# One query product of tile 0 and its key scores: computed ahead of the loop over experts, or within its first steps

## The chip, the cores and the metric

The kernel runs on one core of one Trainium2 chip. The metric is the device time of one execution in microseconds (us), the median of several runs. A core has five engines that run their own instruction lists and meet only at semaphores: TensorE (PE in the profile; its weight loads stand apart as PEld), VectorE (DVE), ScalarE (ACT), GpSimd (POOL) and SyncE (SP). Sixteen DMA engines move data between HBM and the on-chip memory SBUF. Matrix products land in PSUM, which has eight banks.

## The reference

One decoder layer over 256 tokens of width 1024. A mixer (a state-space group and an attention group) comes first, then a layer norm, then the part that most of the time goes to, a retrieval over 16,384 one-neuron experts:

```python
q = (xt @ w_query).reshape(T, PEER_HEADS, 2, PEER_KEY_DIM // 2)      # T 256, 8 heads, 2 x 128
s = jnp.einsum('thcd,hckd->thck', q, sub_keys)                       # 2 x 128 key scores of each head
s_top, i_top = lax.top_k(s, PEER_TOPK)                               # 16 of each half
cand = s_top[:, :, 0, :, None] + s_top[:, :, 1, None, :]             # 16 x 16 pairs
g_s, g_pos = lax.top_k(cand, PEER_TOPK)                              # 16 experts of each token and head
...
h = gelu(einsum('td,thkd->thk', xb, expert_u[e_idx]))
y = einsum('thk,thkd->td', softmax(g_s) * h, expert_v[e_idx])
```

So each token takes 8 x 16 = 128 experts, and of each expert a row of 1024 numbers of u and one of 1024 numbers of v. Everything is float32.

## The kernel before

**Tiles and steps.** The 256 tokens are two tiles of 128, one token on each partition. The loop over experts has 256 steps g: steps 0 to 127 are tile 0 and the rest tile 1. Sixteen steps in a row belong to one head, counted u = 0 to 15 over both tiles; step k of head u handles the k-th expert of every token of the tile.

**One step g** goes through four engines. POOL issues an indirect DMA (L2163) that fetches row eidx of in_uv for each of the 128 tokens, 1 MB in all, into one of 8 slots of SBUF (10 slots from step 160 on; the tiles that hold slots are named late, ring and wring). DVE multiplies the u half of the slot with the tokens and sums (L2044, called the dot below). ACT then runs three short activations (all recorded at L1260): Gelu of the dot, a multiplication with the gate, and a 64-column diagonal matrix from the result. PE adds the v half, weighted by this diagonal, to the sum in PSUM (`weighted`, L1209, eight records of 64x512); at its end it counts up row_used. POOL may fetch step g + 8 into the same slot once row_used has come to g + 1. Step 0 has in addition the product of the tokens with the factor ALPHA, also L1209 (ps<-x_sb,late).

**Work beside the steps.** All other work of tile 1 (attention, output projection, norms) and the queries of the heads to come are laid among the steps by a table written out by hand, `step_tables`. An entry `put(engine, k, what, ...)` means that this engine does `what` right after its own part of step k, in the order in which the entries were put. The entries that matter here, with the step they stand at:

- DVE `choose`, u, part: the 15 parts of the choice of head u's experts (L1797 to L1847). For u = 2 part 0 stands at step 9: `choice_step(2, 0)` is 16 * 2 - 23. Part 0 waits until ACT has copied that head's key scores from PSUM to SBUF (tile s_all).
- ACT `soft` of u = 1 at step 5, `gate_squares` and `compressed` (an Exp) at step 9, `gate_root` at step 12, `exps` of pair m at steps 10, 16, 23 and so on; each of these but gate_squares needs another activation table than Gelu, so that two ACT_TABLE_LOAD stand around it.
- PE `compressed` at step 4 (L1050), which DVE reads at step 8 (`compressed`, L1562 tmp<-ps,cst and L1909), and `scores` of pair m at steps 5, 11, 18 and so on (L1079 and L1082), which DVE reads at steps 9, 15, 22 (`maxima`, L1934).

**Queries.** Tile 0 has eight query products, one for each head: `query_part` (L989, 32 records) multiplies the tokens with a weight piece; ACT copies the result (`query_copy`); `key_scores` (L1012, 4 records) multiplies it with the keys; ACT copies that to s_all (`key_scores_copy`). Products 0 and 1 stand ahead of the loop in any case. The constant EARLY tells how many do; the others are put into the table by `queries`, each in two halves of 16 records:

```python
for n, k in enumerate((14, 26, 38, 47, 79)):
    queries(0, EARLY + n, k, 1, 3)
```

where `queries(i, n, k, 1, 3)` puts the halves on PE at steps k and k + 1, the copy on ACT at k + 4, the key scores on PE at k + 5 and their copy on ACT at k + 8. With EARLY = 3 product 2 (of head 2) stands ahead of the loop, behind the two gate products of tile 1 (`late_gate`, `first_gate`, L788 and L797), whose results ACT passes through Silu; its key scores follow on PE, and the copy of these on ACT stands at step 0.

Among the other conditions at the loop's start, POOL holds gathers 4 and 6 until the products L788 and L797 are done with the memory that they land in.

Of the kernel before, what the change touches and what calls it, by code (L numbers as in the profile page):

```python
# [83 lines left out]

KEPT = (1, 2, 3)

EARLY = 3
SLOT_ORDER = [0, 1, 2, 3, 6, 7, 4, 5]
LENT_SLOT = 7
LENT = (52, 93)  # L90
# [3 lines left out]
def step_tables():  # L94
# [3 lines left out]
    def put(eng, k, what, *n):  # L98
        at[eng][k].append((what, *n))
# [3 lines left out]
            put("dve", choice_step(u, part), "choose", u, part)  # L103
        put("act", choice_step(u, 8) + 1, "soft", u)

    put("act", 0, "s", 0, EARLY - 1)
    for part, step in enumerate((8, 10, 14)):
        put("dve", step, "late_norm", part)
    put("act", 9, "gate_squares")
# [7 lines left out]
    for m in range(NU[1] // 2):  # L117
        k = 5 + 20 * m // 3
# [14 lines left out]
        put("pe", k + copy + 1, "s", i, n)  # L133
        put("act", k + 2 * copy + 1, "s", i, n)

    for n, k in enumerate((14, 26, 38, 47, 79)):
        queries(0, EARLY + n, k, 1, 3)
    put("pe", 57, "mT", 0)
    put("dve", 60, "mT", 0)
# [183 lines left out]
def layer(nc, x, xT, wts, conv, prm, normw, posT, w2, ln, skT, uv, const, out):  # L323
# [8 lines left out]
    with ctx:  # L332
# [271 lines left out]
        def await_taken(eng, *name):  # L604
            b, n = J[name]
            eng.wait_ge(free[b], n + 1)
# [148 lines left out]
        def _(pe):  # L755
# [220 lines left out]
            def query_part(i, n, part, parts):  # L976
                first_piece, first, heads = QUERIES[i][n]
                if part == 0:
                    if i:
                        for half in range(2):  # L980
                            await_taken(pe, "hT", i, half)
                    query[0] = query_weights(i, first_piece)
                    query[1] = await_free(pe, "q", i, n)
                w, o = query
                blocks = 2 * heads // parts
                for c in range(part * blocks, (part + 1) * blocks):
                    at = c % 2 * P
                    for k in range(KD):
                        last = mm(o[:, c * P:(c + 1) * P], w[:, first + c // 2, k, at:at + P], hTails[i][:, k, :], start=k == 0, stop=k == KD - 1)  # L989
                if part == parts - 1:  # L990
                    filled(last, "q", i, n)
# [14 lines left out]
            def key_scores(i, n):  # L1006
                piece, first, heads = QUERIES[i][n]
                pe.wait_ge(sk_here, 16)
                await_taken(pe, "q", i, n)
                o = await_free(pe, "s", i, n)  # L1010
                for c in range(2 * heads):
                    last = mm(o[:, c * NKEY:(c + 1) * NKEY], qpTs[i][n][:, c, :], sk[:, 4 * piece + 2 * first + c, :], start=True, stop=True)  # L1012
                filled(last, "s", i, n)
# [184 lines left out]
            late_gate(1)  # L1198
            key_scores(0, 1)
            first_gate(1)  # L1200
            for n in range(2, EARLY):
                query_part(0, n, 0, 1)
                key_scores(0, n)

            def quadrants(o, factor, values, start, stop):
                for t in range(2):
# [49 lines left out]
        def _(act):  # L1256
# [165 lines left out]
            def query_copy(i, n):  # L1422
                o = await_full(act, "q", i, n)
                blocks = 2 * QUERIES[i][n][2]
                taken(f(qpTs[i][n][:, 0:blocks, :], o[:, 0:blocks * P].rearrange("p (h t) -> p h t", h=blocks), ACT.Copy), "q", i, n)
# [7 lines left out]
            def key_scores_copy(i, n):  # L1433
                piece, first, heads = QUERIES[i][n]
                o = await_full(act, "s", i, n)
                place_of = (i * PH + sum(group[2] for group in QUERIES[i][:n])) * 2 * NKEY
                taken(f(s_all[:, place_of:place_of + heads * 256], o[:, 0:heads * 256], ACT.Copy), "s", i, n)
# [58 lines left out]
            for g in range(NG):  # L1496
                o = await_full(act, "z", g, 1)
                taken(f(z_gates[:, g * 512:(g + 1) * 512], o, ACT.Silu), "z", g, 1)
            for n in range(2, EARLY):
                query_copy(0, n)  # L1500
                if n < EARLY - 1:
                    key_scores_copy(0, n)
            act.wait_ge(halves_ready, 4)
            for g in range(NT * STEPS):
                u, k = g // TOPK, g % TOPK
# [715 lines left out]
```

## Time and profile before

| | |
|---|---|
| time of the runs | 913.88 us median of 3 (913.46 to 914.13) |
| the profiled execution | 916.07 us, of which the span from the first to the last instruction is 914.2 us |
| mean clock of TensorE | 0.84 of full speed |
| busy in the span | PE 735.0, DVE 596.1, ACT 411.9, POOL 304.7 us |
| moved by DMA | 332.21 MB, of which 268.45 MB by the gathers' queue |

All times of the rows below are us from the span's start. A row of a timeline gives start, length, engine, line, operation, what is written and read, and the number of records; in brackets stands how long the engine was idle before and whose end it waited for. The granted clock of TensorE (PEclk) is 1.00 at 2.4 GHz and 0.50 at 1.2 GHz.

### The profile page before, as it was taken

The numbers are of one execution on the slowest core, as the hardware profiler recorded it, in microseconds if no ns is written. First come the engines' busy times: TensorE is split into PE (matmuls) and PEld (weight loads), VectorE is DVE, ScalarE is ACT, GpSimd is POOL, SyncE is SP. The second block draws the span as 40 slices with busy tenths as digits, with TensorE's granted clock in tenths as the row PEclk, the third lists the DMA queues.
The fourth block names the chain that finished last, engine by engine and source line by source line (L and its number), as shares of the span: only waits on it lengthen the run. The fifth ranks groups of instructions, "written<-read, shape, count | busy, mean of one in ns | idle before, by whom it ended". The sixth has DMA issues, their size and how long they took to land.

```text
span 914.2 us, 11720 instructions
## 1 busy us (share of the span) xinstructions
PE 735.0 (80%) x4014; PEld 337.8 (37%) x4016; DVE 596.1 (65%) x1406; ACT 411.9 (45%) x1173; POOL 304.7 (33%) x304
## 2 busy tenths in 40 slices
PE   7999999999959889797797687867666676666664
PEld 6886665656514445342143241413211111101110
DVE  1622861647998878675769576787767666667545
ACT  1144314533588676643344435554343434434333
POOL 0010023002436454523245344344434334344330
PEclk9999999999979799999597878877867656667776
DMA  7633644759999999999999999999999999999993
GB/s 277 251 139 137 223 187 191 312 197 381 385 413 420 398 396 419 422 422 421 416 420 421 422 421 420 420 420 421 421 421 420 422 419 423 420 420 422 421 420 131
DMA packets 47342, 332.21 MB, mean 363 GB/s; under 512 B 6161, under 2 KB 6193, under 8 KB 10545
## 3 DMA queue, kind: packets, MB, share of 16 engines
q0 software_dynamic: 37152, 268.45, 71.0%
q1 hardware_dynamic: 10130, 63.01, 17.8%
q8 instruction: 32, 0.52, 0.2%
q14 instruction: 28, 0.23, 0.1%
HBM read 330.37 MB, written 1.06 MB: 363 GB/s over the span
## 4 chain that ended last, share of the span: by engine, by line
PE 42%; DMA 38%; DVE 10%; ACT 6%; issue 3%; POOL 1%; DVEq 0%; SPq 0%; ACTq 0%; POOLq 0%
DMA late<-in_uv,eidx 22%; DMA ring<-in_uv,eidx 9%; PE ps L1209 9%; DMA wring<-in_uv,eidx 7%; PE ps L781 6%; PE ps L805 6%; PE ps L989 5%; ACT late L1260 3%; PE ps L929 3%; DVE late L2044 3%; PE ps L953 2%; DVE ring L2044 2%; ACT L1260 2%; PE ps L788 2%; PE ps L797 2%
## 5 line engine op out<-in xcount | busy, mean ns | idle before, releaser
L1260 ACT ACTIVATE late<-late 128x1 f32<-128x1 f32 (+3 forms) x787 | 222.3, 285 | 328.6 <-DVE late L2044 306.7
L1209 PE MATMUL ps<-late 64*64 64x512 f32 x976 | 168.4, 780 | 67.6 <-ACT late L1260 67.4
L1209 PE MATMUL ps<-ring,late 64*64 64x512 f32 x912 | 158.7, 784 | 76.4 <-ACT late L1260 76.4
L2044 DVE CUSTOM_DVE_ANT_0 late<-late,x_sb 128x1024 f32<-128x1024 f32 x122 | 149.3, 1224 | 81.9 <-DMA late<-in_uv,eidx 80.9
L2163 POOL DMA_INDIRECT late<-in_uv,eidx x120 | 136.1, 1134 | 176.5 <-PE ps L1209 165.4
L2044 DVE CUSTOM_DVE_ANT_0 ring<-ring,x_sb 128x1024 f32<-128x1024 f32 x114 | 139.5, 1224 | 79.9 <-DMA ring<-in_uv,eidx 79.1
L2163 POOL DMA_INDIRECT ring<-in_uv,eidx x114 | 123.3, 1081 | 173.6 <-PE ps L1209 155.7
L1209 PEld LDWEIGHTS ps<-late 64*64 64x64 f32 x976 | 32.4, 158 | 180.5 <-ACT late L1260 164.5
L1260 ACT ACT_TABLE_LOAD x69 | 88.5, 1283 | 18.8 <-PE ps L781 11.0
L1209 PEld LDWEIGHTS ps<-ring,late 64*64 64x64 f32 x912 | 29.7, 157 | 172.9 <-ACT late L1260 159.7
L1260 ACT ACTIVATE tmp<-ps 128x512 f32<-128x512 f32 (+4 forms) x77 | 37.5, 494 | 66.1 <-PE ps L781 41.2
L781 PE MATMUL ps<-tmp,wring 128*128 128x256 f32 x256 | 58.0, 391 | 4.7 <-DMA wring<-in_wts 4.7
L805 PE MATMUL ps<-wring,tmp 128*128 128x347 f32 (+3 forms) x192 | 57.7, 458 | 0.0
L781 PEld LDWEIGHTS ps<-tmp,wring 128*128 128x128 f32 x256 | 50.3, 197 | 12.0 <-DMA tmp<-in_xT 4.7
L1209 PE MATMUL ps<-wring,late 64*64 64x512 f32 x160 | 34.4, 946 | 17.7 <-ACT late L1260 17.6
L989 PEld LDWEIGHTS ps<-tmp,wring 128*128 128x128 f32 x352 | 41.4, 195 | 10.7 <-issue 10.7
L989 PE MATMUL ps<-tmp,wring 128*128 128x128 f32 x352 | 43.7, 282 | 0.0
L805 PEld LDWEIGHTS ps<-wring,tmp 128*128 128x128 f32 x192 | 36.1, 189 | 20.0 <-issue 0.5
L1260 ACT ACTIVATE late<-ps 128x512 f32<-128x512 f32 (+5 forms) x27 | 12.8, 497 | 55.9 <-PE ps L805 40.1
L2044 DVE CUSTOM_DVE_ANT_0 wring<-wring,x_sb 128x1024 f32<-128x1024 f32 x20 | 24.6, 1228 | 16.8 <-DMA wring<-in_uv,eidx 16.8
L929 PE MATMUL ps<-wring,late 128*128 128x512 f32 x64 | 29.9, 602 | 0.0
L1562 DVE TENSOR_TENSOR late<-late 128x256 f32<-128x256 f32 (+3 forms) x52 | 20.4, 419 | 14.2 <-ACT late L1260 14.1
(281 smaller groups left out, 796.0 us busy)
## 6 DMA issues: line engine op xcount, KB each, us to landing
wring<-in_wts SPq DMA_DIRECT2D x12, 2048.0 KB, 7.5
kT<-in_wts SPq DMA_DIRECT2D x4, 1024.0 KB
ring<-in_wts SPq DMA_DIRECT2D x3, 1024.0 KB, 10.5
wring<-in_wts SPq DMA_DIRECT2D x2, 1428.0 KB, 5.8
wring<-in_wts SPq DMA_DIRECT2D x2, 1388.0 KB, 6.4
ring<-decay_sums SPq DMA_DIRECT2D x2, 1024.0 KB, 5.7
ring<-in_wts SPq DMA_DIRECT2D x1, 2048.0 KB, 7.2
wkeep<-in_wts SPq DMA_DIRECT2D x1, 2048.0 KB, 13.0
```

Of the source, the lines that this page charges most:

```text
L781: last = mm(o[:, 0:T], w[:, c % 4, k, :], xT_sb[:, k, :], start=k == 0, stop=k == KD - 1)
L788: last = mm(o, xT_sb[:, k, i * P:(i + 1) * P], wz[:, k, :], start=k == 0, stop=k == KD - 1)
L797: last = mm(o, xT_sb[:, k, i * P:(i + 1) * P], w[:, k, :], start=k == 0, stop=k == KD - 1)
L805: last = mm(o[:, 0:width], xT_sb[:, k, i * P:(i + 1) * P], w[:, k, :], start=k == 0, stop=k == KD - 1)
L929: last = mm(mix[half], mixTs[0][n][:, c, :], mix[2][:, c, half * 512:(half + 1) * 512], start=n % 2 + c == 0, stop=n % 2 + c == 4, skip_gr ...
L953: last = mm(mix[half], mixTs[1][n][:, c, :], weights, start=n % 2 + c == 0, stop=n % 2 + c == 4, skip_group_check=True)
L989: last = mm(o[:, c * P:(c + 1) * P], w[:, first + c // 2, k, at:at + P], hTails[i][:, k, :], start=k == 0, stop=k == KD - 1)
L1209: last = mm(o[t][n * HD:(n + 1) * HD, :], factor[tokens, :], values[tokens, n * 512:(n + 1) * 512], start=start, stop=stop, skip_group_che ...
L1260: return nc.scalar.activation(out, in_, func, **kw)
L1562: return V.tensor_tensor(out, a, b, op)
L2044: V.tensor_tensor_reduce(out=u_row, in0=u_row, in1=h_sb[:, i, :], scale=1.0, scalar=0.0, op0=ALU.mult, op1=ALU.add, accum_out=hdot[:, e, k ...
L2163: G.indirect_dma_start(row(slots[g]), None, uv, bass.IndirectOffsetOnAxis(eidx[:, u % 2, k:k + 1], 0)).then_inc(row_here[slots[g]], 16)
```

## The change

EARLY becomes 2, and the tuple of the tile 0 queries gets a 1 in front. So product 2 leaves its place ahead of the loop; its halves stand on PE behind steps 1 and 2, its copy on ACT behind step 5, its key scores on PE behind step 6, and their copy on ACT behind step 9. The other products stay at their steps. Product 2 now uses PSUM bank 3 for both results (2 and 3 before) and the SBUF place in tile late that the later products use.

```diff
-EARLY = 3
+EARLY = 2
@@ step_tables
-    put("act", 0, "s", 0, EARLY - 1)
@@ step_tables
-    for n, k in enumerate((14, 26, 38, 47, 79)):
+    for n, k in enumerate((1, 14, 26, 38, 47, 79)):
         queries(0, EARLY + n, k, 1, 3)
@@ TensorE's program, ahead of the loop
             key_scores(0, 1)
             first_gate(1)
-            for n in range(2, EARLY):
-                query_part(0, n, 0, 1)
-                key_scores(0, n)
@@ ScalarE's program, ahead of the loop
                 taken(f(z_gates[:, g * 512:(g + 1) * 512], o, ACT.Silu), "z", g, 1)
-            for n in range(2, EARLY):
-                query_copy(0, n)
-                if n < EARLY - 1:
-                    key_scores_copy(0, n)
```

**TensorE at the loop's start, before.** In this listing `ps<-ring,tmp` is the last gate product, `ps<-tmp,wring` the query product and `ps<-sk,tmp` its key scores; `ps<-x_sb,late` opens step 0, and four of the products `64x512` are one weighted sum (the profile records each product of the program twice).

```order
L797 MATMUL ps<-ring,tmp 128x512 x8
L989 MATMUL ps<-tmp,wring 128x128 x16
L1012 MATMUL ps<-sk,tmp 128x128 x2
L1209 MATMUL ps<-x_sb,late 64x512 x4
L1209 MATMUL ps<-late 64x512 x16
L1209 MATMUL ps<-ring,late 64x512 x4
L1050 MATMUL ps<-tmp 128x30 x8
```

The same place with the change (lines are four or one lower from here on).

```order
L796 MATMUL ps<-ring,tmp 128x512 x8
L1205 MATMUL ps<-x_sb,late 64x512 x4
L1205 MATMUL ps<-late 64x512 x8
L988 MATMUL ps<-tmp,wring 128x128 x8
L1205 MATMUL ps<-late 64x512 x4
L988 MATMUL ps<-tmp,wring 128x128 x8
L1205 MATMUL ps<-late 64x512 x4
L1205 MATMUL ps<-ring,late 64x512 x4
L1049 MATMUL ps<-tmp 128x30 x8
```

The query product and its scores no longer part the gate product from the loop; the two halves stand behind the sums of steps 1 and 2.

**ScalarE at step 9, before.** `tmp,st<-s_all` are the two squares of `gate_squares`, `tmp<-tmp 128x240` is the Exp of `compressed`; the last row opens step 10.

```order
L1260 ACTIVATE tmp,st<-s_all 128x512 [waits y_ready]
L1260 ACTIVATE tmp,st<-s_all 128x512
L1260 ACT_TABLE_LOAD
L1260 ACTIVATE tmp<-tmp 128x240 [waits cm_ready]
L1260 ACT_TABLE_LOAD
L1260 ACTIVATE late<-late 128x1 [waits dot_done]
```

With the change.

```order
L1256 ACTIVATE tmp,st<-s_all 128x512 [waits y_ready]
L1256 ACTIVATE tmp,st<-s_all 128x512
L1256 ACT_TABLE_LOAD
L1256 ACTIVATE tmp<-tmp 128x240 [waits cm_ready]
L1256 ACTIVATE s_all<-ps 128x256 [waits bank3_full]
L1256 ACT_TABLE_LOAD
L1256 ACTIVATE late<-late 128x1 [waits dot_done]
```

The copy of head 2's key scores, which stood at step 0, is now the last item of step 9.

**VectorE at steps 8 to 10, with the change.** Its rows are the same as before, in the same order. `row_here` is the arrival of a gather and opens a step; bank 3 is where the key scores now lie, so that `bank3_free` at MAX is ACT's copy of them.

```order
L1554 TENSOR_TENSOR tmp<-ps,cst 128x240 [waits bank2_full]
L1901 TENSOR_REDUCE cst<-tmp 128x16 [waits bank2_free]
L1554 TENSOR_TENSOR tmp<-tmp,cst 128x240 [waits dve_step]
L2036 ISA late<-late,x_sb 128x1024 [waits row_here1]
L2036 ISA late 128x1
L1789 MAX late<-s_all 128x8 [waits bank3_free]
L1790 MAX_INDEX topi<-late,s_all 128x8 [waits choose_step]
L1926 TENSOR_REDUCE nmx<-ps 128x4 [waits bank1_full,bank0_full,choose_step]
L2036 ISA late<-late,x_sb 128x1024 [waits row_here2]
```

Nothing moved on this engine; what moved is the work that its MAX at step 9 waits for.

## Rows read from the trace of the kernel before

**Rows 1.** Windows of the span: busy us of each engine, granted clock, DMA share, GB/s
```profile
245.00:255.00 10.00, 10.00 (x86) 4.17 (x78) 8.66 (x22) 8.06 (x24) 7.13 (x7) 1.00 0.86 318
...
300.00:316.00 16.00, 15.57 (x85) 7.99 (x86) 13.70 (x36) 9.38 (x30) 6.41 (x5) 0.68 1.01 418
316.00:326.00 10.00, 10.00 (x79) 4.81 (x78) 8.20 (x18) 8.44 (x20) 4.99 (x6) 1.00 0.93 318
326.00:400.00 74.00, 63.91 (x442) 32.72 (x439) 57.97 (x136) 47.39 (x142) 33.87 (x29) 0.93 1.01 421
...
500.00:600.00 100.00, 77.16 (x514) 35.48 (x512) 67.87 (x165) 45.24 (x133) 42.41 (x40) 0.85 1.01 421
```

**Rows 2.** Timeline of ScalarE, 238 to 262 us: start, length, operation
```profile
238.75 1.08 ACT L1260 ACTIVATE tmp<-ps 128x512 f32<-128x512 f32 x2
240.96 0.38 ACT L1260 ACTIVATE tmp<-ps 128x256 f32<-128x256 f32 x1 [1.13 <-PE ps L989]
241.36 1.28 ACT L1260 ACT_TABLE_LOAD   x1
...
243.53 0.36 ACT L1260 ACTIVATE s_all<-ps 128x256 f32<-128x256 f32 x1
...
257.31 0.61 ACT L1260 ACTIVATE tmp<-s_all 128x512 f32<-128x512 f32 x1
...
258.64 1.28 ACT L1260 ACT_TABLE_LOAD   x1
259.94 0.40 ACT L1260 ACTIVATE tmp<-tmp 128x240 f32<-128x240 f32 x1
...
261.65 0.91 ACT L1260 ACTIVATE late<-late 128x1 f32<-128x1 f32 x3
```

**Rows 3.** Timeline of TensorE, 237 to 302 us
```profile
237.19 3.73 PE L989 MATMUL ps<-tmp,wring 128*128 128x128 f32 x32
...
242.05 1.09 PE L1209 MATMUL ps<-x_sb,late 64*64 64x512 f32 x8
243.68 3.87 PE L1209 MATMUL ps<-late 64*64 64x512 f32 x32 [0.53 <-ACT late L1260]
...
248.34 1.97 PE L1050 MATMUL ps<-tmp 128*128 128x30 f32 x16
...
257.46 1.09 PE L1209 MATMUL ps<-late 64*64 64x512 f32 x8 [2.01 <-ACT late L1260]
262.62 1.98 PE L1209 MATMUL ps<-late 64*64 64x512 f32 x8 [4.07 <-ACT late L1260]
...
300.43 1.99 PE L1209 MATMUL ps<-late 64*64 64x512 f32 x8 [2.97 <-ACT late L1260]
```

**Rows 4.** Windows of TensorE alone: busy, granted clock, DMA share, GB/s
```profile
259.00:262.50 3.50, 0.00 (x0) 0.50 1.00 424
...
300.00:310.00 10.00, 9.57 (x38) 0.50 1.02 421
...
334.00:337.50 3.50, 3.50 (x17) 0.51 1.01 426
```

**Rows 5.** Timeline of VectorE, 253 to 262 us
```profile
253.83 0.40 DVE L1562 TENSOR_TENSOR tmp<-ps,cst 128x240 f32<-128x240 f32 x1
...
255.23 1.23 DVE L2044 CUSTOM_DVE_ANT_0 late<-late,x_sb 128x1024 f32<-128x1024 f32 x1
256.38 0.29 DVE L1797 MAX8 late<-s_all 128x8 f32<-128x128 f32 x1
...
257.10 1.22 DVE L1934 TENSOR_REDUCE nmx<-ps 128x4 f32<-128x1024 f32 x1
259.13 1.23 DVE L2044 CUSTOM_DVE_ANT_0 late<-late,x_sb 128x1024 f32<-128x1024 f32 x1 [0.81 <-DMA late<-in_uv,eidx]
...
261.62 1.22 DVE L2044 CUSTOM_DVE_ANT_0 late<-late,x_sb 128x1024 f32<-128x1024 f32 x1 [0.46 <-DMA late<-in_uv,eidx]
```

**Rows 6.** Waits of VectorE, 262 to 297 us: total, times, longest
```profile
DVE late L2044 <- DMA late<-in_uv,eidx: 1.4, 2, 1.0
DVE coef L1937 <- ACT tmp L1260: 1.1, 1, 1.1
```

**Rows 7.** The gathers (L2163) of 200 to 330 us, issue to landing
```profile
DMA to landing us min/median/max: 6.3/10.5/17.7
```

## Prediction

> **What bounds the kernel now.** I read the windows first. From 326 us on the DMA engines are full: 421 GB/s in 326 to 400 and the same 421 in 500 to 600 [rows 1]. From there the end is set by how many gathers are left, 1 MB each, some 2.5 us each; engines can be late by a little without any harm. What counts is therefore how early the stream of gathers gets through its beginning. Between the first gathers and 326 us it runs short twice: in 245 to 255 it moves 318 GB/s, and in 316 to 326 again 318 [rows 1]. Against 421 each costs 10 x (1 - 318/421) = 2.4 us. Between the two it is full (418 in 300 to 316).
>
> The first shortage is that of the loop's start: slots come free only once the first weighted sums are done. The second one is made by engines. The reader is to see in the rows that from 262 us on VectorE has hardly any slack (in 35 us it waits for DMA 1.4 us in two waits, and 1.1 us for ScalarE [rows 6]), that TensorE then waits 2.97 us for ScalarE until 300.43 [rows 3], and that it is busy 15.57 of 16 us and then 10.00 of 10 us up to 326 [rows 1], with the clock at 0.50 in 300 to 310 [rows 4]. So one line of engine work without gaps leads from about step 10 to the weighted sums around 316 us, whose slots the stream is then missing. An engine that is late at step 10 makes the second shortage longer by as much, and that is time at the end. An earlier start of the loop only counts if it also gets through step 9.
>
> **What is taken away ahead of the loop.** The product (3.73 us of TensorE) and its copy (0.38, after a wait of 1.13) stand before ScalarE's table load at 241.36 [rows 2, 3]. Without them ScalarE goes from Silu (ends 239.83) straight to the load, and the first diagonal is ready 1.13 + 0.38 = 1.5 us earlier, at about 242.1 where the first sum began at 243.68. The copy of the scores at step 0 (0.36) goes too, so steps 1 to 5 are 1.8 us early on ScalarE. The first gather behind a sum can then be issued 1.5 us earlier, and the first shortage loses up to 1.5 of its 2.4 us.
>
> **TensorE's clock.** The gate product ends near 237.2, the product with ALPHA takes 1.09 [rows 3], and then TensorE has nothing to do until 242.1: some 3.7 us. The rows show what follows such a gap: after a sum of 1.09 us with 2.01 us idle ahead of it and 4.07 behind, the clock is 0.50 in 259 to 262.5, and the next sum takes 1.98 us in place of 1.09 [rows 3, 4]; likewise after 2.97 us, at 300.43. I take it that the clock falls to 1.2 GHz here too. How long it stays low differs: 300 to 310 in one place, but only the 3.5 us of 334 to 337.5 in another, where sums stood back to back as they do here [rows 4]. I take the short one, and keep 10 us and none as the ends. The Trainium skill (TensorE: Matmul & The Clock Gate, "HAM oscillation") says that a TensorE which waits between groups of products starts every group at the low clock. The rows agree, and by that rule moving the filler out of the gap speaks against this change; the difference is priced below from rows.
>
> **What is put into the first steps, TensorE.** By step 4 TensorE has to do five sums (3.87 / 4 = 0.97 each, 4.8), the two halves (3.73) and the compressed scores (1.97), 10.5 us [rows 3]. From 242.1 that ends at 252.6 at full clock. With 3.4 us at the low clock, which do 1.7 us of work, it ends at 254.3; with 10 us low, at 257.6. VectorE takes these scores up at step 8, at 253.83 before [rows 5], from where to the next dot it is 1.4 us. So the dot of step 9 (255.23 before) stands at 254.1 at best (1.1 early; the landing and VectorE's own work allow no more), at 255.7 with the short low clock (0.4 late), and at 259 with the long one (3.8 late). Gathers 10 and on are issued 0.4 to 4 us later than before, since the halves stand between the sums; the gathers ahead of them cover most of that, and I count for the first shortage a gain of about 1 us. As shown below this gain isn't seen at the end.
>
> **The new wait, step 9.** This is the largest term. Before, VectorE took up part 0 of head 2's choice right behind the dot of step 9, at 256.38, for 0.72 us, then the maxima to 258.3, and waited 0.81 for gather 10 [rows 5]. Now part 0 waits for the copy of the scores, and this stands last in ScalarE's step 9: behind its three activations, the two squares from 257.31, a table load of 1.28 and the Exp that ends at 260.34 [rows 2]. With the copy (0.36) that is 260.7. VectorE then has part 0 (0.72) and the maxima (1.14 until the next can start) left: the dot of step 10 starts at 262.6 in place of 259.13, 3.4 us late. Queued behind the waiting instruction are the maxima, on which ScalarE's exps at step 10 wait, and all later dots; ScalarE loads the Gelu table only when the dot of step 10 is done, so the sum of step 10 (262.62) is late by the same. Of this the 0.46 us that the dot of step 11 waited for its gather [rows 5] is taken up: 3.0 us stay. To this comes the shift of the dot of step 9: -1.1, +0.4 or +3.8. A part of the short low clock's 0.4 is inside the roundings of these starts; I take +0.1. Sum at step 11: 1.9 at full clock, **3.1** with the short low clock, 6.8 with the long.
>
> **What hides it, and how far.** VectorE has the 1.4 us of waits for gathers in 262 to 297 [rows 6], of which 0.46 may be the one I have already used and the other comes at the very end; its wait for ScalarE moves along. The slots: a gather needs at least 6.3 us from issue to landing [rows 7], and its median is 10.5, so gathers issued 3 us later still land in time up to about 310 us and the stream stays full. At 316 this cover is gone. I therefore carry 3.1 us whole to 316, where the shortage grows by it and by the 1 us that the stream had gained. The other costs are nothing: ScalarE has the same two copies and the same table loads, SP's and POOL's lists are unchanged, all later products keep their steps, and the weights of product 2 are in place long before.
>
> Sum: span 914.2 + 3.1 = 917.3. The profiled execution took 916.07 where the median of the runs is 913.88, 2.2 less; against the median the same 3.1 gives **917.0 us**.
>
> **Rivals.**
> 1. The step 9 wait is there, but the low clock stays for longer at the start, as in 300 to 310 [rows 4]. The compressed scores are late, and 4.5 to 6.8 us reach the end: 918.4 to 920.7.
> 2. TensorE's clock doesn't fall at 242. Then 1.9 us: 915.8. The 4.07 us of idle that led to 0.50 speak against it.
> 3. The later low clock falls differently. What is lost at 1.2 GHz in 300 to 310, 9.57 us of work at half speed [rows 4], is worth 4.8 us at full clock. With everything 3 us later the clock may stay low there for a shorter time. If it is a third shorter, a third of that comes back: 3.1 - 1.6 = 1.5, 915.4, which is no change that can be told.
> 4. The other side: the clock doesn't fall at 300 at all. The line of engine work then gains 4.8 and loses 3.1; the second shortage goes from 2.4 to 0.7 us, the stream keeps its 1 us of the first: 1.7 to 2.5 us faster, 911.4 to 912.2. This decides at a wait of TensorE before 300.43 of below about 2 us (the 2.01 ahead of 257.46 was still followed by a sum of 1.09 us); it is 2.97 now [rows 3], and its cause, two table loads around the exps, doesn't change.
> 5. The change does less than it says, since slack that I don't see takes the 3 us up: 913.9, or with the 1 us kept 912.9. For it speaks that DMA is full for most of the time; against it the missing slack in rows 6 and the shortage at 316.
>
> **How the numbers follow.** A tenth of a per cent is 0.9 us; a measurement of this kernel tells about 0.2%, 1.8 us, from no change. Chances: the forecast 0.48 (915.8 to 918.3); rival 1 0.12; rival 2 0.08; rival 3 0.14; rival 4 0.07; rival 5 0.11. Slower by over 0.2% (above 915.7) is the forecast, rival 1 and most of rival 2: 0.65. Faster by over 0.2% is rival 4 and a little of 5: 0.10. The rest is 0.25. The range goes from 912.8, the gaining side of rival 5, to 919.3, within rival 1, which leaves out about 0.07 and 0.08.
>
> **What would show it.** Right: the first L1209 sum at about 242.1; PEclk 0.50 somewhere in 241 to 246; a VectorE wait of 3 to 4.5 us on ScalarE's s_all ahead of MAX8 (L1789) at step 9; the dot of step 10 near 262.7; TensorE's sum after its wait near 300 some 3 us later, 303 to 304; GB/s in 245 to 255 above 318, and in 316 to 330 a longer shortage; 421 behind it. Wrong: if the MAX8 wait is there but the sum at 300 isn't late, the slack was misread (rival 5); if it is late and DMA is full in 316 to 326 all the same, the clock made it up (rivals 3 and 4). If the wait itself is missing or short, ScalarE reached its step 9 much earlier than I think, and the forecast's main term is wrong.

## The result, and the profile after

Over seven runs the changed kernel took **919.38 us** in the median (916.35 to 920.37); the kernel before took 914.13 us in the seven runs beside it (913.46 to 916.07). The ratio is 1.0053, with a 95% interval of 1.0043 to 1.0064: 4.8 us slower, between 3.9 and 5.9. The prediction was 917.0, 3.1 slower, within 912.8 to 919.3. The sign and the mechanism hold, and the size forecast is smaller than the measured one. The ratio on the 913.88 us that the prediction started from gives 918.7, inside the range; the median itself lies 0.1 us above its top. The profiled run took 919.93 us with a span of 918.0. That of before took 916.07, 1.9 us more than the median of its seven; so the spans of the two traces differ by 3.8 us, where the medians differ by 5.3 and the ratio says 4.8. What the two traces show side by side has to come to 3.8.

A word on comparing starts. The profiled run of after reaches the place behind the z products on TensorE at 237.59 us where before reached it at 237.19 [rows 3]. That is 0.40 us of difference from before anything was changed. I call this instant the anchor, and where I say "late" of a later start I have taken the difference of the anchors off.

TensorE of the kernel after, timeline (start, length, line, operation, in brackets the wait ahead of it and on whom):

```profile
237.59 1.09 PE L1205 MATMUL ps<-x_sb,late 64*64 64x512 f32 x8
242.47 3.60 PE L1205 MATMUL ps<-late 64*64 64x512 f32 x16 [3.80 <-ACT late L1256]
246.00 2.05 PE L988 MATMUL ps<-tmp,wring 128*128 128x128 f32 x16
...
249.00 2.05 PE L988 MATMUL ps<-tmp,wring 128*128 128x128 f32 x16
...
252.86 1.97 PE L1049 MATMUL ps<-tmp 128*128 128x30 f32 x16
...
304.03 1.98 PE L1205 MATMUL ps<-late 64*64 64x512 f32 x8 [2.98 <-ACT late L1256]
```

and the granted clock around the first sum (windows: busy of each engine, clock, DMA share, GB/s):

```profile
242.00:243.00 1.00, 0.53 (x4) 0.22 (x8) 1.00 (x1) 0.90 (x5) 0.00 (x0) 0.81 1.00 418
243.00:246.00 3.00, 3.00 (x16) 0.53 (x9) 2.86 (x12) 2.77 (x12) 0.85 (x1) 0.50 1.01 415
246.00:247.00 1.00, 1.00 (x13) 1.00 (x10) 0.82 (x2) 0.84 (x3) 0.70 (x2) 0.98 1.13 344
```

TensorE stands idle for 3.80 us, starts its first sum 1.6 us earlier than before, and does it at 1.2 GHz: the first two sums, 16 records, take 3.60 us, where two sums took 1.95 in the kernels below that kept the clock up. The clock is back at about 246. (The Trainium skill, TensorE: Matmul & The Clock Gate, "HAM oscillation", has a TensorE that waits between groups of products start each at the low clock; this row agrees. Not every wait does it in this kernel: the sum behind 2.01 us of waiting, at 257.46, took 1.09 us [rows 3].)

VectorE, and ScalarE at its step 9:

```profile
254.87 0.41 DVE L1554 TENSOR_TENSOR tmp<-ps,cst 128x240 f32<-128x240 f32 x1 [1.11 <-PE ps L1049]
...
256.07 1.22 DVE L2036 CUSTOM_DVE_ANT_0 late<-late,x_sb 128x1024 f32<-128x1024 f32 x1
261.49 0.30 DVE L1789 MAX8 late<-s_all 128x8 f32<-128x128 f32 x1 [4.19 <-ACT s_all L1256]
...
263.36 1.22 DVE L2036 CUSTOM_DVE_ANT_0 late<-late,x_sb 128x1024 f32<-128x1024 f32 x1
...
265.29 1.22 DVE L2036 CUSTOM_DVE_ANT_0 late<-late,x_sb 128x1024 f32<-128x1024 f32 x1
```

```profile
257.33 0.91 ACT L1256 ACTIVATE late<-late 128x1 f32<-128x1 f32 x3 [2.04 <-DVE late L2036]
...
259.49 1.28 ACT L1256 ACT_TABLE_LOAD   x1
260.78 0.40 ACT L1256 ACTIVATE tmp<-tmp 128x240 f32<-128x240 f32 x1
261.09 0.37 ACT L1256 ACTIVATE s_all<-ps 128x256 f32<-128x256 f32 x1
```

The maxima (L1797 before, L1789 now) followed the dot product of step 9 at once, at 256.38 [rows 5]. Now VectorE stands still for 4.19 us until the copy of the scores, last in ScalarE's step, ends at 261.46. The dot of step 11 is 3.3 us late (265.29 - 237.59 against 261.62 - 237.19), and so is TensorE's sum after its wait near 300 (3.2).

The windows that answer to [rows 1]:

```profile
245.00:255.00 10.00, 10.00 (x84) 6.51 (x80) 8.05 (x20) 6.69 (x19) 5.84 (x5) 0.95 0.99 378
...
270.00:290.00 20.00, 17.55 (x114) 7.52 (x114) 18.33 (x48) 15.62 (x41) 8.90 (x7) 0.83 0.95 366
...
300.00:316.00 16.00, 13.02 (x75) 5.84 (x74) 13.58 (x37) 10.60 (x33) 5.80 (x5) 0.79 1.01 417
316.00:326.00 10.00, 10.00 (x80) 6.00 (x77) 8.74 (x23) 8.98 (x26) 5.89 (x4) 1.00 0.88 328
326.00:400.00 74.00, 62.55 (x440) 31.62 (x438) 56.52 (x128) 47.00 (x137) 33.60 (x28) 0.93 1.00 407
...
500.00:600.00 100.00, 80.06 (x540) 37.59 (x535) 68.34 (x166) 46.74 (x138) 43.23 (x40) 0.85 1.01 421
```

I turn each window into time lost against 421 GB/s, as the prediction did: length x (1 - GB/s / 421).

| stage (us) | before | after |
|---|---|---|
| 245 to 255 | 2.4 | 1.0 |
| 255 to 270 | 0 | 0.8 |
| 270 to 290 | 0.1 | 2.6 |
| 290 to 316 | 0.2 | 0.2 |
| 316 to 330 | 2.5 | 3.1 |
| 330 to 400 | 0 | 1.5 |
| sum | 5.2 | 9.2 |

The sums differ by 4.0 us, 4.4 with the 0.4 of the anchor, which is 0.6 more than the 3.8 by which the spans differ: a part of what is lost here comes back later. The dots of VectorE show where. Counted from step 0 and with the anchors made equal, the dot of after is late by

| step | 11 | 12 to 26 | 32 | 36 | 44 | 52 | 60 to 66 | 100 | 120 | 255 (the last) |
|---|---|---|---|---|---|---|---|---|---|---|
| time before (us) | 261.6 | 265 to 300 | 314 | 325 | 346 | 366 | 391 to 406 | 507 | 562 | 901.2 |
| late (us) | 3.3 | 3.2 | 2.4 | 1.9 | 2.7 | 2.0 | 4.1 | 4.0 | 3.2 | 3.2 |

The last dots, of before and then of after:

```profile
901.22 1.22 DVE L2044 CUSTOM_DVE_ANT_0 late<-late,x_sb 128x1024 f32<-128x1024 f32 x1
```

```profile
904.85 1.22 DVE L2036 CUSTOM_DVE_ANT_0 late<-late,x_sb 128x1024 f32<-128x1024 f32 x1
```

The early start gained its 1.4 us in 245 to 255. It was then lost in a place that the prediction had called full, 270 to 290. Another 1.5 us went at 350 to 400. GpSimd's list of gathers shows the former. Issues of before, then of after:

```profile
258.85 0.94 POOL L2163 DMA_INDIRECT late<-in_uv,eidx  x1 [0.35 <-PE ps L1209]
264.90 0.94 POOL L2163 DMA_INDIRECT late<-in_uv,eidx  x1 [5.12 <-PE ps L1209]
270.37 0.94 POOL L2163 DMA_INDIRECT late<-in_uv,eidx  x1 [4.53 <-PE ps L1209]
273.95 1.37 POOL L2163 DMA_INDIRECT ring<-in_uv,eidx  x1 [2.64 <-PE ps L1209]
```

```profile
262.82 0.94 POOL L2155 DMA_INDIRECT late<-in_uv,eidx  x1 [0.30 <-issue]
266.98 0.94 POOL L2155 DMA_INDIRECT late<-in_uv,eidx  x1 [3.22 <-PE ps L1205]
273.33 1.03 POOL L2155 DMA_INDIRECT late<-in_uv,eidx  x1 [5.42 <-PE ps L1205]
277.50 1.42 POOL L2155 DMA_INDIRECT ring<-in_uv,eidx  x1 [3.14 <-PE ps L1205]
```

From 264 on a gather waits for the slot that the last sum leaves, and the sums of steps 10 to 12 are late. Only two gathers (266.98, 273.33) are issued in the 14 us from 263 to 277, where 14 us of full stream take five or six of 2.5 us. Before issued four there (264.90, 270.37, 273.95 and 275.87) and stayed at 419 with what was queued; from 228 to 263 both had issued 16. Two gathers fewer are 5 us of the stream, of which 2.6 were lost.

### The profile page after: what moved, and what is told of

Same layout as the page of the kernel before. It is cut to its first block, busy times and chain, and to the rows that moved or that the text cites. A ratio compares the mean times of both kernels' runs of the same rounds, so it can differ in the third digit from the quotient of the medians.

```text
span 918.0 us, 11720 instructions
## 1 busy us (share of the span) xinstructions
PE 736.1 (80%) x4014; PEld 337.4 (37%) x4016; DVE 596.4 (65%) x1406; ACT 412.2 (45%) x1173; POOL 303.2 (33%) x304
## 4 chain that ended last, share of the span: by engine, by line
PE 43%; DMA 38%; DVE 10%; ACT 5%; issue 3%; POOL 1%; DVEq 0%; SPq 0%; ACTq 0%; POOLq 0%
DMA late<-in_uv,eidx 27%; DMA ring<-in_uv,eidx 11%; PE ps L1205 10%; PE ps L780 6%; PE ps L804 6%; PE ps L988 5%; DVE late L2036 3%; PE ps L928 3%; ACT late L1256 3%; PE ps L952 2%; DVE ring L2036 2%; PE ps L796 1%; PE ps L787 1%; ACT L1256 1%; ACT tmp L1256 1%
## 5 line engine op out<-in xcount | busy, mean ns | idle before, releaser
L1205 PE MATMUL ps<-ring,late 64*64 64x512 f32 x912 | 161.7, 796 | 79.5 <-ACT late L1256 79.5
L1205 PE MATMUL ps<-late 64*64 64x512 f32 x976 | 165.3, 767 | 70.8 <-ACT late L1256 70.6
```

What stands on the lines that cost most here:

```text
L1205: last = mm(o[t][n * HD:(n + 1) * HD, :], factor[tokens, :], values[tokens, n * 512:(n + 1) * 512], start=start, stop=stop, skip_group_che ...
```

## The experiments

Two theories stood against each other at first. Theory 1, that of the prediction: VectorE's wait at step 9 carries the loss. Theory 2: the loss comes from TensorE's front, the gap, the low clock and the products between the first sums. Ratios are against the kernel before, run beside each group of four kernels: its median was 914.31 us beside the first four, 914.23 beside the next and 914.28 beside the last.

### The copy moved alone, on the kernel before

```diff
-    put("act", 0, "s", 0, EARLY - 1)
...
     put("act", 9, "compressed")
+    put("act", 9, "s", 0, EARLY - 1)
```

> The kernel before with one edit: ScalarE copies the key scores of head 2 at the end of its step 9 in place of step 0; the query product stays ahead of the loop. Theory 1 (the new wait of VectorE at step 9 carries the loss): VectorE waits about 3.9 us ahead of the MAX8 of step 9, the dot of step 10 starts at about 262.6 in place of 259.1, the sum of step 24 some 3 us later than 300.4, and the time is 3.0 us above that of before, about 917. Theory 2 (the low clock at the start and the product between the first sums carry it): within 1 us of before. Theory 3 (what the changed kernel lost in 372 to 384 us, behind a low clock at 356, is a matter of where the clock falls): 1.5 to 2 us more or less than theory 1 says.

Measured: 918.84 us (917.87 to 920.48), ratio 1.0050 (1.0035 to 1.0065). VectorE:

```profile
254.50 1.22 DVE L2044 CUSTOM_DVE_ANT_0 late<-late,x_sb 128x1024 f32<-128x1024 f32 x1
259.92 0.29 DVE L1797 MAX8 late<-s_all 128x8 f32<-128x128 f32 x1 [4.19 <-ACT s_all L1260]
...
261.78 1.22 DVE L2044 CUSTOM_DVE_ANT_0 late<-late,x_sb 128x1024 f32<-128x1024 f32 x1
...
263.71 1.22 DVE L2044 CUSTOM_DVE_ANT_0 late<-late,x_sb 128x1024 f32<-128x1024 f32 x1
```

The same wait of 4.19 us stands ahead of the maxima, with TensorE's front as it was, and nearly the whole loss is there: 4.6 us by the ratio, more than the 3.0 that theory 1 named. The expectation's theory 3 allowed 1.5 to 2 us more by where the clock falls; what the traces say of that is told below, with the stretch from 326 on. The wait alone is enough for the loss.

### The choice one step later, on the kernel after

```diff
         return part // 2
+    if u == 2:
+        return TOPK * u - 22 + part
```

> The changed kernel with one edit: all 15 parts of head 2's choice stand one step later on VectorE (10 to 24 in place of 9 to 23), so that nothing on VectorE's step 9 waits for the copy of the scores; the query product stays within the first steps. Theory 1: no VectorE wait of over 1 us at steps 9 and 10 on tile s_all, the dot of step 10 at about 259, ScalarE's step 10 about 1 us later than before the change, and the time 2.5 to 4 us below that of the changed kernel, 915 to 916.5. Theory 2: no more than 1 us below the changed kernel, 918.5 or more.

Measured: 914.85 us (911.97 to 916.44), ratio 1.0002 (0.9991 to 1.0013). VectorE does the dot of step 10 first and then waits only 1.78 us (the exps of that choice, on ScalarE, move by a step with it):

```profile
258.12 1.22 DVE L2038 CUSTOM_DVE_ANT_0 late<-late,x_sb 128x1024 f32<-128x1024 f32 x1
...
261.13 0.29 DVE L1791 MAX8 late<-s_all 128x8 f32<-128x128 f32 x1 [1.78 <-ACT s_all L1258]
```

With the low clock and the interleaved products still in it, the kernel is back at the time of before. (It has the early start too, and a wait of 1.78 us where the expectation wanted none above 1.) Together the two decide for theory 1 as the main term.

### Filler in the gap, on the kernel after

The kernel computes an additional product that nobody reads, 32 products of 128x128 as the moved one has.

```diff
             first_gate(1)
+            spare = query_weights(0, 1)
+            await_free(pe, "sc", 1)
+            for c in range(2):
+                for k in range(KD):
+                    mm(ps[:, 2, c * P:(c + 1) * P], spare[:, 0, k, c * P:(c + 1) * P], hTails[0][:, k, :], start=k == 0, stop=k == KD - 1)
```

> The changed kernel with one edit: TensorE computes a product of 32 records into a free PSUM bank ahead of the product with ALPHA, whose result nobody reads, so that it isn't idle for 3.8 us and should keep the clock at 1.00. Theory 1: the compressed scores are ready about 1.7 us earlier, the dot of step 9 at 254.5 to 255, and as the wait of step 9 stays, the time falls by 1 to 1.3 us below the changed kernel, about 918. Theory 2: it falls by 3 us or more, to 916 or less.

Measured: 917.89 us (917.62 to 919.06), ratio 1.0037 (1.0024 to 1.0051). TensorE:

```profile
236.38 3.73 PE L1204 MATMUL ps<-tmp,wring 128*128 128x128 f32 x32
240.04 1.09 PE L1210 MATMUL ps<-x_sb,late 64*64 64x512 f32 x8
241.36 1.95 PE L1210 MATMUL ps<-late 64*64 64x512 f32 x16 [0.23 <-ACT late L1261]
```

The clock stays at 1.00, the two sums take 1.95 us, and the dot of step 11 is 2.4 us late instead of 3.3. At the end the filler is worth 1.5 us by the medians (919.38 to 917.89), though the two intervals overlap (1.0043 to 1.0064 and 1.0024 to 1.0051).

### Both together

> The changed kernel with both edits, the choice of head 2 one step later and the product that nobody reads. Theory 1: no wait at step 9 and no low clock at the start, so the start of the loop 1.5 us ahead is left over less the copy at step 9: 913 to 914.5, about the kernel before or up to 1 us below it. Theory 3: 1.5 to 2 us to either side by where the clock falls later.

Measured: 913.72 us (912.12 to 914.80), ratio 0.9989 (0.9979 to 0.9999). Against the kernel with the choice moved alone the filler gives 1.1 us. So the low clock costs about 1.1 to 1.5 us by the medians, with the long wait and without it, as if the two terms added up. Here too the intervals overlap. In the traces the filler makes the dot of step 11 earlier behind the anchor by 0.9 us in the first pair and by 1.9 in this one (25.48 and 23.58).

### The copy earlier in ScalarE's step 9, on the kernel before

As the first kernel, with the copy at the head of step 9's list, or between its squares and its table load.

```diff
+    put("act", 9, "s", 0, EARLY - 1)
     put("act", 9, "gate_squares")
```

> As the run with the wait alone (the kernel before with ScalarE's copy of head 2's key scores in its step 9), but the copy is the first item of the step, ahead of the two squares, the table load and the Exp, whose 3 us no longer stand between. If the time follows the length of the wait: VectorE waits some 1.3 us, of which 0.8 is the time that it waited for gather 10 anyway and 0.46 that for gather 11, and the time is within 0.5 us of before, some 914.5. If any new wait at that place costs several us (by upset order or by the clock), 917 or more, as with the long wait.

> The same with the copy behind the two squares and ahead of the table load and the Exp. If the time follows the length of the wait: it is 2.6 us, the dot of step 10 is 1.8 us late, 1.3 stay, and the time is 1.3 to 2 us above before, 915.5 to 916.5 (with the excess over the wait that the long wait showed, 4.5 measured for 3.0 carried, 2.0). Otherwise as the long wait, 918 to 919.

Measured: first in the list 914.87 us (912.86 to 916.53), ratio 1.0004 (0.9994 to 1.0013); in the middle 915.12 us (913.60 to 917.98), ratio 1.0011 (1.0002 to 1.0021). The waits are 1.25 and 2.47 us; the first line is of the former kernel, the second of the latter:

```profile
257.20 0.30 DVE L1797 MAX8 late<-s_all 128x8 f32<-128x128 f32 x1 [1.25 <-ACT s_all L1260]
```

```profile
257.73 0.29 DVE L1797 MAX8 late<-s_all 128x8 f32<-128x128 f32 x1 [2.47 <-ACT s_all L1260]
```

A wait of 2.47 us costs 1.0, less than expected, and one of 1.25 nothing that can be told, where 4.19 cost 4.6. The early part of a wait is taken up, by the 0.81 and 0.46 us that VectorE waited for its gathers [rows 5].

### The product left in the gap, its scores moved

The kernel before, with the third product on TensorE ahead of the loop as it was, its copy at ScalarE's step 1 and its scores at TensorE's step 3 and ScalarE's step 5.

```diff
-    put("act", 0, "s", 0, EARLY - 1)
+    put("act", 1, "q", 0, EARLY - 1)
+    put("pe", 3, "s", 0, EARLY - 1)
+    put("act", 5, "s", 0, EARLY - 1)
...
-                key_scores(0, n)
...
-            for n in range(2, EARLY):
-                query_copy(0, n)
-                if n < EARLY - 1:
-                    key_scores_copy(0, n)
```

The table of PSUM banks is changed to fit (the scores' bank is given out with those of the loop).

> A version meant to be better: the kernel before, whose query product of head 2 stays on TensorE ahead of the loop, where it fills the time in which ScalarE does Silu and loads its table; only the two copies on ScalarE and the key scores move into the loop (ScalarE's copy of the product to step 1, the key scores on TensorE to step 3, their copy to step 5), four steps ahead of the choice. Theory 1 (what costs is the wait of step 9, then the low clock at the start): neither is there, the first sum comes at about 242.1 in place of 243.68, and the loop's first ten steps run up to 1.5 us ahead: 912.5 to 913.5. If the gain of the first sum doesn't reach step 24 (VectorE's step 10 waits for gather 10 in the kernel before), no change, 914.

Measured: 913.18 us (912.04 to 915.25), ratio 0.9990 (0.9981 to 0.9999).

```profile
236.81 3.73 PE L991 MATMUL ps<-tmp,wring 128*128 128x128 f32 x32
240.48 1.09 PE L1210 MATMUL ps<-x_sb,late 64*64 64x512 f32 x8
241.80 3.39 PE L1210 MATMUL ps<-late 64*64 64x512 f32 x28 [0.23 <-ACT late L1261]
```

This has the gain of the change (the first sum 1.5 us earlier) without its two costs: TensorE's product fills its own gap, and the scores are there before VectorE asks.

### Both repairs, and the copy first

The kernel with both repairs, and the copy of the scores at the head of ScalarE's step 9.

> The run with both edits (choice of head 2 one step later, product that nobody reads ahead of the loop), and the copy of the scores first in ScalarE's step 9. There VectorE still waited 1.9 us for that copy at step 10; now this is 0 to 0.5. If every us of such a wait reaches the end, 1 to 1.5 us below that run's 913.7: 912.3 to 912.8. If it is hidden there by the gathers, the same as that run.

Measured: 913.28 us (911.34 to 916.28), ratio 0.9985 (0.9975 to 0.9995). The expectation had 912.3 to 912.8, or the same as the kernel with both repairs (913.72) if the wait was hidden there. VectorE's wait ahead of the maxima is gone in this trace, and the time is the same within the intervals: so the wait of 1.91 us that the kernel with both repairs had there cost nothing that can be told. Both this and the kernel above are ahead of before by about 0.1%, at the edge of what can be told.

### VectorE's delay without ScalarE

The three long waits cost more than they make step 11 late (4.6 for 2.5, 4.8 for 3.3, 3.4 for 2.4, all against the one trace of before). Is the surplus VectorE's or ScalarE's? These kernels are before with maxima that nobody reads in VectorE's list; nothing moves on another engine.

```diff
+    at["dve"][9].insert(0, ("pad", 13))
...
+                    elif what == "pad":
+                        for _ in range(n[0]):
+                            link(V.max(pad, cst[:, 0:P]))
...
+        pad = sb("pad", [P, 8])[:, :]
```

> The kernel before with 13 maxima of 128x128 that nobody reads (0.32 us each, one behind the other, 4.2 us) put into VectorE's list at step 9, ahead of head 2's choice. Nothing is moved on ScalarE or TensorE. VectorE's delay is as long as its wait of 4.2 us was in the kernel with the copy of the scores alone moved, which lost 4.5 us. Theory A (it is VectorE's delay that costs, whatever makes it): 918 to 919.5, ratio near 1.005, and again shortages in 255 to 316 and 350 to 400 besides a longer one at 316. Theory B (a part of the loss, 1 us or more, comes from ScalarE's changed order at step 9, a load and exps standing elsewhere): 917 or less, about 3 us of loss, as the sum on record said.

> The same with 20 maxima, 6.4 us of delay at step 9. If the loss grows one for one with the delay behind a cover of 1 to 1.5 us that the first part of it fills: 2.2 us more than with 13, 920 to 921.5. If the steep part between 2.5 us (1.0 lost) and 4.2 us (4.5 lost), 2 us for each, goes on: 922.5 to 924. If the loss between them was one jump (a product that finds the clock low instead of high) it stays at about 919.

> The same 13 maxima at step 72, near 420 us, where the DMA engines are full and VectorE waits for its gathers 19 us in 50. If only work ahead of the last shortage reaches the end: 914.2, no change (ratio 0.999 to 1.001). If a late slot costs the stream here too: up to 4 us slower, 918.

> The same 13 maxima at step 20, near 291 us, ahead of the shortage at 316 but behind the loop's start. If one line of engine work leads to 316 and the whole delay is handed on: the shortage of 316 to 330 grows from 2.5 to about 6 us and the time to 917.5 to 919. If the cover at step 20 is larger than at step 9 (slots filled further ahead): 914.5 to 916.

| kernel | us (lowest to highest) | ratio (95%) | above the one at step 72 |
|---|---|---|---|
| 4.2 us at step 9 | 920.26 (919.25 to 921.84) | 1.0061 (1.0044 to 1.0078) | 3.5 |
| 6.6 us at step 9 | 922.56 (922.03 to 923.19) | 1.0088 (1.0071 to 1.0105) | 5.8 |
| 4.2 us at step 72 | 916.74 (915.07 to 919.38) | 1.0029 (1.0017 to 1.0042) | 0 |
| 4.2 us at step 20 | 922.06 (920.92 to 923.45) | 1.0082 (1.0064 to 1.0100) | 5.3 |

(The 20 maxima of the second kernel took 6.55 us, not 6.4.) Taken as they stand, the first and the last lie above everything that was expected of them (at most 919.5 and 919). The second lies in the range of "the steep part goes on" (922.5 to 924), but it is only 2.3 us above the first for 2.3 us more of delay, where the steep part wanted 2 us for each. The delay at step 72 cost 2.5 us, where one of its two expectations was no change and the other up to 4 us. At its place nothing is lost. Here is VectorE of that kernel, and below the same dots of before:

```profile
427.56 4.24 DVE L2053 MAX8 pad<-cst 128x8 f32<-128x128 f32 x13
431.83 1.22 DVE L2046 CUSTOM_DVE_ANT_0 ring<-ring,x_sb 128x1024 f32<-128x1024 f32 x1
434.20 1.23 DVE L2046 CUSTOM_DVE_ANT_0 ring<-ring,x_sb 128x1024 f32<-128x1024 f32 x1 [0.34 <-DMA ring<-in_uv,eidx]
```

```profile
430.59 1.23 DVE L2044 CUSTOM_DVE_ANT_0 ring<-ring,x_sb 128x1024 f32<-128x1024 f32 x1 [3.39 <-DMA ring<-in_uv,eidx]
434.73 1.23 DVE L2044 CUSTOM_DVE_ANT_0 ring<-ring,x_sb 128x1024 f32<-128x1024 f32 x1 [2.12 <-DMA ring<-in_uv,eidx]
```

The 4.24 us go into waits for DMA of 3.39 and 2.12 us; one dot is late by 1.2 and the next waits for its gather again. The loss is elsewhere, in the rate of the full stream (window 500 to 800 of before, then of the kernel with the delay at step 72):

```profile
500.00:800.00 300.00, 216.29 (x1230) 68.66 (x1232) 209.16 (x515) 132.38 (x400) 122.00 (x120) 0.74 1.01 421
```

```profile
500.00:800.00 300.00, 212.86 (x1219) 66.77 (x1217) 208.19 (x511) 131.59 (x399) 121.11 (x121) 0.74 1.01 419
```

All four of these kernels move 419 GB/s there, and all ten others, before and after among them, 421. The dots say it more finely: from step 160 (664 us in before) to step 255 they take 237.37 to 237.51 us in the ten and 238.24 to 238.26 in the four, 0.84 us more. What the four have in common is the new tile of 32 bytes in a partition, which is allocated ahead of the tiles that hold the gathers' slots. The same rate over the 490 us from 420 to the end makes 1.7 us, the larger part of the loss of that kernel. So I read the others against it (last column). Then 4.2 us at step 9 cost 3.5, and the 2.3 us more cost 2.3, one for one. The dot of step 11 is 3.3 and 5.2 us late in them. The delay at step 20 cost 5.3, more than its length (TensorE's sum near 300 was late by 4.5 us in it), but its interval (5.8 to 9.1 us before the 2.5 are taken off) includes 4.2.

The surplus of the kernels with the moved copy isn't seen in the delay alone: 3.5 against 4.6. The intervals overlap (3.2 to 5.9 us for the copy alone), so theory B, a part of 1 us for ScalarE's order, is neither shown nor ruled out. Nor is the surplus itself sure. The kernels with the delay at steps 20 and 72 have the order of before up to step 11, and their dot of step 11 stands 24.43 and 23.44 us behind the anchor, where that of before stands at 24.43. Against the 23.44 the three long waits are 1.0 us later still, and little of the surplus is left.

## Why the prediction was right, and where it was too small

**The early start: right.** The first sum stood at 242.47, which is 242.1 with the anchors made equal, as forecast.

**The clock: right.** It fell in a gap of 3.80 us and was low for about 3.5 us. Forecast were 3.7 and 3.4. The compressed scores ended at 254.83 (254.4; forecast 254.3) and the dot of step 9 began at 256.07 (255.7, as forecast).

**The new wait: right.** 4.19 us, within the 3 to 4.5 named; the dot of step 10 at 263.0 (forecast 262.6 to 262.7); 3.3 us late at step 11 where the sum said 3.1; the sum near 300 at 303.6, within 303 to 304. The first experiment shows that this wait alone is enough for nearly the whole loss, the second that the loss goes with it.

**The low clock's price: right.** Rival 2, the change at full clock, was put 1.2 us below the forecast. The filler kernel is that case. Its dot of step 9 is 0.9 us nearer to the anchor than that of after (253.97 - 236.38 against 256.07 - 237.59), that of step 11 too, and at the end the medians give 1.1 to 1.5 us, with intervals that overlap. The rounding of 0.4 to 0.1 us in the sum was wrong: the dot of step 9 is 0.4 us late against before, and 3.3 in place of 3.1 at step 11 is made by that.

**The cover between 255 and 316: wrong in place, nearly right in size.** The prediction had the stream stay full until about 310, because a gather needs 6.3 to 10.5 us and would land in time for its dot. Landing in time is not the same as a full stream. In 270 to 290 it moved 366 GB/s, since two gathers were issued in 14 us. Up to 330 the stages lose 7.7 us where before lost 5.2, and with the 0.4 of the anchor that is 2.9 us, near the 3.1 carried. But it was paid in 255 to 290 and hardly in 316 to 330 (3.1 against 2.5), so "316 to 330 a longer shortage" holds only by 0.6 us, and the 1.4 us gained at the start are inside this sum.

**"Full from 326 on": wrong, but it isn't what the forecast lacks.** 326 to 400 moved 407 GB/s instead of 421; 1.5 us were lost in 350 to 400. It goes with TensorE's clock. The fourteen traces fall into two groups:

| traces | time at 1.2 GHz in 326 to 366, from the mean clock | GB/s in 350 to 400 |
|---|---|---|
| after, copy moved alone, filler, both repairs and copy first, delay at step 72 | 6.8, 6.8, 10.2, 6.8, 6.8 us | 408, 408, 403, 408, 405 |
| the nine others, before among them | 3.4 us in eight, none in one | 419 to 421 |

In before and in after the stretch looks like this:

```profile
354.00:362.00 8.00, 8.00 (x61) 4.36 (x60) 6.99 (x15) 3.31 (x12) 2.18 (x3) 1.00 1.02 421
```

```profile
354.00:362.00 8.00, 7.59 (x30) 3.47 (x30) 6.84 (x15) 4.37 (x15) 1.17 (x1) 0.58 1.01 419
```

In after TensorE waits 2.56 us for ScalarE until 354.41, its clock falls, and a sum then takes 1.99 us instead of 1.09. The slot that these sums leave comes late, and the gather into it is issued only after the longest wait of this stretch:

```profile
363.89 0.94 POOL L2155 DMA_INDIRECT ring<-in_uv,eidx  x1 [6.83 <-PE ps L1205]
```

In 374 to 378 the stream moves 336 GB/s. The other four of the group have such a wait of 6.7 to 7.1 us behind their low clock as well. No experiment changed this alone, so it is read from traces and not shown by one. And it isn't a mark of the long wait: two of the five kernels have none (the copy first with both repairs, and the delay at step 72, whose order up to 427 us is that of before). What makes the low clock last 3.4 us in one trace and 6.8 in another of the same order stays **open**.

**The size: the traces give the 3.1, the medians more.** At the last dot, with the anchors made equal, after is 3.2 us behind before, which is what the sum carried. The 1.7 us between the 3.1 and the 4.8 of the ratio aren't in this pair of traces. The step that is in doubt is the one from the profiled execution to the median: "against the median the same 3.1" takes it that the change costs a usual execution what it costs this one, which was 2.2 us slower. One more trace speaks on this. The kernel with the delay at step 72 does the work of before up to there, and in its trace (915.84 us) the dots of steps 38 to 44 are 2.3 us earlier behind the anchor than in that of before, 1.0 of it at step 11 already. Its dot of step 10 didn't wait for gather 10, where before waited the 0.81 us that the prediction counted inside its 3.4. Against that trace the dot of step 11 of after is 4.3 us late (27.70 against 23.44). So the cover that the prediction took from one trace may be too large for a usual execution. It is argued from single traces, and the cause of the 1.7 us stays **open**; a residue of that size can't be shared out among stages when two traces of one order differ by 2.3.

**The rivals.** Rival 1 (918.4 to 920.7) covers the measured time, but not by its mechanism: it wanted a low clock of 10 us, and there were 3.5. Rivals 2 and 5 fall by the rows above. Rival 4 falls for this trace: the clock did fall near 300, behind the same wait (2.98 us) with the same slow sum (1.98). But its condition, a wait of below about 2 us, isn't what decides: in the kernel with the copy first in ScalarE's step the same sum followed a wait of 3.04 us, took 1.09 us, and the clock stayed at 1.00 from 290 to 328. (Rival 4's own sum, 1.7 us of the second shortage and 1.0 of the first, makes 2.7 us at the most, not 2.5.) The condition of rival 3 came true. A mean clock of 0.79 in 300 to 316 is 2 x 16 x 0.21 = 6.7 us at 1.2 GHz, where the 0.68 of before [rows 1] makes 10.2, a third less. The dots show that something of it came back, 3.2 us late at step 26 and 1.9 at step 36, and that it was gone again by step 60. TensorE's 13.02 us of busy time in the 16, where before had 15.57 [rows 1], say nothing on this: the missing 2.98 are the wait, which now lies inside the window. And the shorter low clock isn't the change's doing for certain, since the kernel with the delay at step 72 has 6.8 us there as well, with the order of before.

## What to carry to other kernels

An instruction that a strictly ordered engine takes up early must not depend on the last item of another engine's step: place the producer by when its consumer comes up in that engine's list, not by when its own inputs are ready. Work that fills a gap of TensorE is worth leaving there even if it isn't urgent; what may move is only the part on the path (here ScalarE's wait for the product and its copy, which gave the early start; at the end it was worth 0.1%). And before a stream is called full, count the issues in a stretch, with what is still queued ahead of it, against what the stream takes in it: a landing in time for its user says nothing on the fullness. Lastly, one trace is one execution. Where the forecast takes its cover (waits of half a microsecond) from a single trace, a second trace of the same kernel tells how far that cover can be trusted.

## What the runs showed of the hardware that was not expected

A tile of 32 bytes in a partition, allocated ahead of the buffers of the gathers, went with a rate of 419 instead of 421 GB/s in the full stretch of four kernels out of four. In their traces the dots from step 160 to the last took 238.24 to 238.26 us instead of 237.37 to 237.51 in the ten others. The one kernel of the four whose delay fell into waits was 2.5 us (1.6 to 3.8) slower at the end. The tile wasn't tried by itself. (The Trainium skill, DMA: Bandwidth & Descriptors, "How a descriptor splits into AXI transactions", says that a descriptor that doesn't start on a 256-byte boundary costs additional beats. A shift of the slots may be of that kind. No run here shows at which addresses the slots start in either layout, and the page gives no price for a start of a transfer's target in SBUF, so this stays a guess.)

The low clock of TensorE differed in length behind nearly equal waits. Near 300 us, behind waits of 2.97 to 3.04 us for ScalarE, it stood at 1.2 GHz for 10.0 to 10.2 us in some traces (before, filler), 6.8 in others (after, copy alone, delay at step 72), and not at all in one (copy first); before and the kernel with the delay at step 72 had the same order of work up to there.

ScalarE's table load took 1.28 us in every place shown and the next activation began 0.01 us behind it (259.49, 260.78). The Trainium skill (ScalarE: Activation LUTs, "What ACT_TABLE_LOAD costs") adds a drain of 1.38 us to each switch; the trace has no such idle time behind or ahead of this load, and the measurement decides.
